# S5 recurrence inside the retention's tile loop: column tile by column tile, with its operators and u kept in DRAM, and the GLU after the retention

## The chip, the cores and the metric

The kernel runs on the 8 cores of one Trainium2 chip. Every core executes the same program on its own share of the tokens; no core waits for another for data. The metric is the device time of the slowest core, in microseconds (us).

## What is computed

One layer of a hybrid decoder. The input projection gives u (for the S5 head group) and q, k, v, g (for the retention head group). The parts that the change touches are these:

```
lam_bar = exp(lam * dt);  b_bar = (lam_bar - 1) / lam * b
bu = einsum(u, b_bar)                      # 64 groups of 16 channels, 64 complex states each
xs = scan over positions of  x = lam_bar * x + bu        (first x: the given state)
y  = Re(einsum(xs, c)) + d * u
y  = gelu(y);  y = y * sigmoid(y @ w_glu + b_glu)
...
o, ret = retention_chunked(rotary(q), rotary(k), v, ret0)   # 8 heads of 128
ret_out = silu(g) * group_norm(o)
x = x + concat(y, ret_out) @ w_out
x = x + (silu(gate) * up) @ w_ffn_out      # gate, up = rms_norm(x) @ w_ffn_in
```

Outputs are the tokens after a last norm, and the last S5 and retention states.

## The kernel before, in words

Each core holds 17 tiles of 128 tokens: 8 "prefix" tiles, whose only use is the state before its own half of the sequence, 8 own tiles, and one tile with 16 decode sequences of 8 tokens. The program is a row of blocks; all engines meet between two of them. Within a block each engine has its own instruction list, in an order written out by hand, and semaphores tie the lists together.

*Block 1, the norm, the u projection and the S5 operators (up to L720 or so).* ScalarE, VectorE and TensorE each walk a loop over a step t. In step t ScalarE takes the square sum of tile t (`norm_act_head`, L338), VectorE makes the scale and the scaled tile `hb` (L317 to L324), TensorE transposes it (`turn`, L405), ScalarE copies the transposed halves to `ring` (L525), SP stores them to `hT_d`. TensorE multiplies three tiles at a time with `wblk` to give u (`project`, L418; three or two column tiles of u in a step), and ScalarE and VectorE take turns to evict them to `uT` in SBUF (L534, L722). In some steps VectorE builds one column tile of the operators `Wop` (in steps `W_AT`; TensorE transposes it one step later, L437, ScalarE evicts it, L547) and of `Cop` (in steps `C_AT` = 9 to 20). The order in a step of ScalarE is: head of tile t, copies of tile t-1, evictions of u, and last the eviction of `Wop`, which TensorE makes at the end of its own step t-1.

*Still block 1, the recurrence.* When all of u stands in SBUF, VectorE computes the table of rotations E8c and E8s (a chain of `cmul`, L119 to L128) and then walks four pairs of column tiles. TensorE gives the inputs of the states (`state_in`, L459: 64 matmuls of 32 rows each, four row groups side by side) for the prefix and for the own tokens, ScalarE evicts them to `wzp`, `wzr` and `wzs`, VectorE turns them, scans them (L789), turns them back into `Xb`; TensorE makes y from `Kop`, `Cop` and `Xb` (`out`, L476 and L482), VectorE adds d*u (L801), and ScalarE applies the gelu (L575).

*Block 2, the GLU (L854 to L903).* 24 groups of 8 matmuls (L881), sigmoid on ScalarE, product on VectorE. The loads of the retention's weights and tables, and a memset of `qm` on GpSimd (L857), stand in this block too.

*Block 3, the retention (L905 to L1262).* Four head pairs hp, 17 tiles t each: steps n = 17 hp + t, 0 to 67, and two more. In step n TensorE does, in this order: `kv_proj` of tile n (L996, 16 matmuls of 512 columns); for the tile before, p = n-1, when it is not a prefix tile, the transposes of q and k (L1045, L1047); half of `qg_proj` of tile n (L1011); scores of p (L1056); the other half; the transpose of the result of o = n-2 (L1066); the sum k^T v of p (L1078); the output of p (L1091, L1097). VectorE does: rotary of q of p (L1204 to L1207), group norm of o (L1233 to L1245), the mask of p's scores (sT, L1253), rotary of k of n. In the eight prefix steps of a head pair TensorE has only `kv_proj` and L1078, and one product for the sample state (L1025), whose sum VectorE makes (L1214).

*Block 4, output projection and FFN.* SP waits until the last state outputs are stored, then loads the residual `xn`; TensorE starts with `mixT` times `wo` (L1344) in four PSUM banks and then needs VectorE's addition to `xn` (L1390). The rest is FFN (L1367, L1380), which the change does not touch.

Of the kernel before, what the change touches and what calls it, by code (L numbers as in the profile page):

```python
# [36 lines left out]
def build():  # L37
    nc = bass.Bass("TRN2", target_bir_lowering=False)
    es = ExitStack()
    with es:  # L40
# [19 lines left out]
        s5i = din("s5i", [128, 16, 2, 32])  # L60
        r0 = din("r0", [16, 8, 128, 128])
        cosd = din("cosd", [NT, 128, 64])
        sind = din("sind", [NT, 128, 2, 64])
# [8 lines left out]
        s5s_o = dout("s5s", [128, 16, 2, 32])  # L72
        retp_o = dout("retp", [8, 128, 128])
        rets_o = dout("rets", [16, 8, 128, 128])
        hT_d = nc.dram_tensor("hT_d", [NT, 128, 16, 128], BF16).ap()

# [13 lines left out]
        cf = keep("cf", [128, 16, 32])  # L90
        (DT, A_, TH, EA, U0, F1, SN, CS, LR, LI, KR, KI, T0, T1, DEN, T2) = [cf[:, i, :] for i in range(16)]
# [46 lines left out]
        wkv = [at(base + 34816 + 16384 * i, "wkv%d" % i, [128, 16, 512], BF16) for i in range(2)]  # L138
        wqg = [at(base + 16384 + 51200 * i, "wqg%d" % i, [128, 16, 512], BF16) for i in range(2)]
        room["at"] = 83968  # L140
        wo = [at(base + 16384 + 32768 * i, "wo%d" % i, [128, 16, 1024], BF16) for i in range(2)]
        cos_t = sb("cos_t", [128, NT, 64])
        sin_t = sb("sin_t", [128, NT, 2, 64])
# [17 lines left out]
        sg, gs = pair("sg", [128, 256]), pair("gs", [128, 256])  # L161
# [7 lines left out]
        vm = sb("vm", [128, 2, 16, 128], BF16)  # L169
        r0f = [sb("r0f0", [128, 16, 128]), at(gam_base, "r0f1", [128, 16, 128])]  # L170
        r0b = sb("r0b", [128, 2, 16, 128], BF16)

        s_tab = sem("ret_tables")
        s_kvw = [sem("wkv%d_in" % i) for i in range(2)]
        s_qgw = [sem("wqg%d_in" % i) for i in range(2)]
# [10 lines left out]
        s_wo = [sem("wo%d_in" % i) for i in range(2)]  # L186
        NTIL = 4 * NT

        def load_two(g, hp, dst, s_w, offs):
            for i, off in enumerate(offs):  # L190
                c0 = off + hp * 256
                g.dma_start(out=dst[hp % 2][:, :, i * 256:(i + 1) * 256],
                            in_=w_in[:, c0:c0 + 256].rearrange("(k p) c -> p k c", p=128)).then_inc(s_w[hp % 2], 16)

        def load_kv(g, hp):
            load_two(g, hp, wkv, s_kvw, (2048, 3072))
# [21 lines left out]
        def kth(n):  # L218
# [3 lines left out]

        room["at"] = 0
        uT = sb("uT", [128, 8, 8, NCH], BF16)
        Wop = sb("Wop", [128, 8, 8, 2, 128], BF16)
        Cop = sb("Cop", [128, 32, 9, 2, 32], BF16)
        mark1 = room["at"]  # L230
        wblk = [sb("wblk%d" % i, [128, 16, 128], BF16) for i in range(8)]
        LPr = sb("LPr", [128, 32, 9])
        LPi = sb("LPi", [128, 32, 9])
        Bb = sb("Bb", [128, 32, 2, 16])
        Bp = sb("Bp", [128, 8, 2, 4, 32], BF16)
        pr = [sb("pr%d" % i, [128, 4, 9, 16]) for i in range(4)]
        bst_t = at(base + 67584, "bst_t", [128, 32, 2, 16])
        xa = [at(base + 86016 + 8192 * i, "xa%d" % i, [128, D]) for i in range(2)]
# [4 lines left out]
        Kop = at(base + mark1, "Kop", [128, 8, 8, 128], BF16)  # L243

        room["at"] = mark1 + 16384
        E8c = sb("E8c", [128, 32, TC])
        E8s = sb("E8s", [128, 32, TC])
        Rt = sb("Rt", [128, 32, TC])
        L8 = sb("L8", [128, 5, 32])
        R8, C8, S8, L8r, L8i = [L8[:, i, :] for i in range(5)]  # L250
        Xb = sb("Xb", [128, 2, 8, 144], BF16)
        ysb = [sb("ysb%d" % i, [128, 432]) for i in range(2)]
        rt2 = sb("rt2", [128, 2, 8, TC])
        carry = sb("carry", [128, 2, 8])
        ctm = sb("ctm", [128, 2, 8])
        s5pf = sb("s5pf", [128, 2, 32])
        s5i_t = at(gam_base, "s5i_t", [128, 16, 2, 32])
        rt1 = at(gam_base + 4096, "rt1", [128, 2, 8, TC])
        wzp = at(mix_base, "wzp", [128, 2, 2, 8, TC])
        wzr = at(mix_base + 8192, "wzr", [128, 2, 2, 8, TC])  # L260
        wzs = at(mix_base + 16384, "wzs", [128, 2, 8, 16])
        yS = at(mix_base + 18432, "yS", [128, 8, 8, 144], BF16)
        TS = [(0, 3), (3, 6), (6, 8)]
        wg, s_wg = at(base + 51200, "wg", [128, 8, 1024], BF16), sem("wg_in")

        s_id, s_lam, s_gam, s_misc, s_bc, s_s5i = [sem(x + "_in") for x in ("id", "lam", "gam", "misc", "bc", "s5i")]
# [5 lines left out]
        s_u, s_uev = sem("u_mm"), [sem("u_ev%d" % i) for i in range(2)]  # L272
        s_zero, s_Bq, s_Bp, s_Cop, s_wt, s_wev, s_k, s_kz, s_kev, s_ops = [sem(x) for x in (
            "ops_zeroed", "Bq_done", "Bp_done", "Cop_done", "W_tr", "W_ev", "K_mm", "K_zeroed", "K_ev", "ops_steps")]
        s_si, s_sev, s_xb, s_y, s_yd, s_gl, s_z, s_wf, s_fino = [sem(x) for x in (
            "state_mm", "state_ev", "Xb_done", "y_mm", "y_sum", "gelu", "s5_steps", "wz_used", "fin_out")]
# [10 lines left out]
        def u_view(g, ct):  # L287
            nt = min(3, NT - g * 3)
            return (uT[:, ct, :, g * 48:g * 48 + nt * 16].rearrange("p t (l c) -> p l t c", c=16),
                    ps[ct % 4][:, 0:nt * 128].rearrange("p (l t c) -> p l t c", t=8, c=16))  # L290
# [57 lines left out]
        with nc.Block(no_gpsimd_drain=True) as block:  # L348
# [47 lines left out]
            def _(pe):  # L396
# [67 lines left out]
                def out(cp):  # L464
                    pe.wait_ge(s_xb, cp + 1)
                    if cp == 0:
                        pe.wait_ge(s_kev, 8)
# [1136 lines left out]
```

## Time and profile before

| | us |
|---|---|
| three runs | 2167.1, 2167.2, 2229.35 (median 2167.2) |
| the profiled execution | 2169.71 |
| its span on the slowest core, core 0 | 2168.2 |
| span of the other cores | 2156.3 to 2165.5 |
| TensorE busy (PE) | 1843.8, 85% |
| VectorE busy (DVE) | 900.1, 42% |
| ScalarE busy (ACT) | 443.4, 20% |
| GpSimd busy (POOL) | 278.9, 13% |

The busy time of an engine is summed over stages that have different limits, so that it has to be read stage by stage. "PEclk" is the granted clock of TensorE as a share of 2.4 GHz. Times of instructions are of one execution on core 0, and 1.5 us of the execution lie outside the span.

### The profile page before, as it was taken

The numbers are of one execution on the slowest core, as the hardware profiler recorded it, in microseconds if no ns is written. First come the engines' busy times: TensorE is split into PE (matmuls) and PEld (weight loads), VectorE is DVE, ScalarE is ACT, GpSimd is POOL, SyncE is SP. The second block draws the span as 40 slices with busy tenths as digits, with TensorE's granted clock in tenths as the row PEclk, the third lists the DMA queues.
The fourth block names the chain that finished last, engine by engine and source line by source line (L and its number), as shares of the span: only waits on it lengthen the run. The fifth ranks groups of instructions, "written<-read, shape, count | busy, mean of one in ns | idle before, by whom it ended". The sixth has DMA issues, their size and how long they took to land.

```text
span 2168.2 us, 32554 instructions; the slowest of 8 cores (2156.3 to 2168.2 us)
## 1 busy us (share of the span) xinstructions
PE 1843.8 (85%) x11909; PEld 1014.6 (47%) x12000; DVE 900.1 (42%) x1706; ACT 443.4 (20%) x1063; POOL 278.9 (13%) x267
## 2 busy tenths in 40 slices
PE   1789333179989898977999999999999999999997
PEld 1456222144444444433455565466456546645653
DVE  6488888853545455531342311311321131131127
ACT  3454321133323232320230000000000000000014
POOL 3002000011222322230101111011011101101100
PEclk9999555589999999988999999999999999999999
DMA  9652000668559493929638686097368619727704
GB/s 213 150 168 93 2 1 1 77 133 176 109 129 184 119 195 105 200 51 262 59 60 77 90 84 61 15 122 66 33 96 80 59 19 117 71 28 99 76 6 170
DMA packets 287835, 209.17 MB, mean 96 GB/s; under 512 B 204192, under 2 KB 254752, under 8 KB 283968
## 3 DMA queue, kind: packets, MB, share of 16 engines
q0 software_dynamic: 242176, 100.67, 41.4%
q1 hardware_dynamic: 45504, 106.42, 16.3%
q8 instruction: 99, 1.62, 0.3%
q14 instruction: 56, 0.46, 0.1%
HBM read 279.91 MB, written 27.82 MB: 142 GB/s over the span
## 4 chain that ended last, share of the span: by engine, by line
PE 71%; DMA 3%; ACT 1%; issue 1%; DVE 1%; DVEq 0%; SPq 0%; another core or an unknown queue 0%; ACTq 0%; POOL 0%; POOLq 0%
PE ps L1367 32%; PE ps L1380 16%; PE ps L996 10%; PE ps L1344 5%; PE ps L1011 5%; DMA rets<-r0f 2%; DMA xn<-xs 1%; PE ps L1094 1%; ACT mixT L1172 0%; DMA hTc<-hT_d 0%; PE ps L1091 0%; PE ps L312 0%; PE ps L1025 0%; PE ps L1066 0%; PE ps L1078 0%
## 5 line engine op out<-in xcount | busy, mean ns | idle before, releaser
L1367 PE MATMUL ps<-mixT,wgu 128*128 128x384 bf16 x4224 | 687.7, 326 | 1.5 <-ACT mixT L344 1.3
L1367 PEld LDWEIGHTS ps<-mixT,wgu 128*128 128x128 bf16 x4224 | 413.1, 98 | 275.1 <-issue 1.8
L1380 PE MATMUL ps<-w,actT 128*128 128x512 bf16 x1551 | 340.1, 379 | 12.2 <-DVE actT L1421 10.8
L1421 DVE TENSOR_TENSOR actT<-sil,ps 128x384 bf16<-128x384 f32 x132 | 73.1, 554 | 610.8 <-ACT sil L1462 610.8
L1390 DVE TENSOR_TENSOR xn<-xn,ps 128x512 f32<-128x512 f32 x252 | 171.4, 687 | 274.6 <-PE ps L1380 176.8
L996 PE MATMUL ps<-wkv,hTc 128*128 128x512 bf16 x1059 | 247.8, 384 | 6.6 <-PEq L853 2.2
L1462 ACT ACTIVATE sil<-ps 128x384 f32<-128x384 f32 x132 | 64.9, 491 | 901.1 <-PE ps L1367 901.1
L1380 PEld LDWEIGHTS ps<-w,actT 128*128 128x128 bf16 x1584 | 154.6, 98 | 197.1 <-issue 11.6
L1324 POOL DMA_DIRECT2D wgu<-w_f x88 | 100.6, 1149 | 633.3 <-PE ps L1367 555.8
L996 PEld LDWEIGHTS ps<-wkv,hTc 128*128 128x128 bf16 x1088 | 104.9, 99 | 127.2 <-issue 13.0
L1344 PE MATMUL ps<-wo,mixT 128*128 128x512 bf16 x563 | 129.6, 389 | 14.4 <-DVE xn L1390 11.7
L418 PE MATMUL ps<-ring,wblk 128*128 128x384 bf16 (+1 forms) x768 | 124.5, 323 | 15.1 <-DMA wblk<-w_in 13.2
L459 PE MATMUL ps<-uT,Wop 32*128 32x144 bf16 (+1 forms) x1024 | 30.4, 302 | 122.9 <-ACT wzs L565 74.1
L1011 PE MATMUL ps<-wqg,hTc 128*128 128x512 bf16 x564 | 132.3, 379 | 0.6
L418 PEld LDWEIGHTS ps<-ring,wblk 128*128 128x128 bf16 x768 | 75.6, 100 | 59.4 <-issue 20.1
L1344 PEld LDWEIGHTS ps<-wo,mixT 128*128 128x128 bf16 x576 | 57.1, 100 | 84.4 <-issue 21.2
L459 PEld LDWEIGHTS ps<-uT,Wop 32*128 32x128 bf16 x1024 | 26.5, 134 | 126.6 <-issue 126.4
L1011 PEld LDWEIGHTS ps<-wqg,hTc 128*128 128x128 bf16 x576 | 53.6, 98 | 52.9 <-issue 0.2
L405 PE MATMUL ps<-ident,hb 128*128 128x128 bf16 x272 | 21.6, 243 | 53.7 <-DVE hb L324 52.2
L1147 ACT ACTIVATE kx<-ps,kdec_t 128x128 f32<-128x128 f32 x136 | 43.1, 371 | 111.9 <-PE ps L996 111.8
L1204 DVE TENSOR_TENSOR rA<-kx,cos_t 128x256 f32<-128x256 f32 x68 | 31.8, 468 | 81.0 <-ACT kx L1147 80.7
L476 PE MATMUL ps<-uT,Kop 128*128 128x288 bf16 (+2 forms) x136 | 24.9, 323 | 34.1 <-DVE Xb L837 34.0
(206 smaller groups left out, 1539.5 us busy)
## 6 DMA issues: line engine op xcount, KB each, us to landing
wgu<-w_f POOLq DMA_DIRECT2D x88, 512.0 KB, 10.5
hTc<-hT_d SPq DMA_DIRECT2D x68, 512.0 KB, 4.9
w<-w_f POOLq DMA_DIRECT2D x11, 2048.0 KB, 18.9
xa<-xs SPq DMA_DIRECT2D x17, 1024.0 KB, 9.0
xn<-xs SPq DMA_DIRECT2D x3, 3072.0 KB, 38.7
y<-yo SPq DMA_DIRECT2D x18, 512.0 KB, 2.8
hT_d<-ring SPq DMA_DIRECT2D x17, 512.0 KB, 10.4
wkv<-w_in POOLq DMA_DIRECT2D x8, 1024.0 KB, 25.1
```

The source lines that it names most:

```text
L418: ins = pe.matmul(ps[m % 4][:, 0:nt * 128], wblk[ct][:, k, :], ring[g % 2][:, 0:nt, k, :], start=(k == 0), stop=(k == 15))
L459: ins = pe.matmul(ps[q][:, r * 256:r * 256 + cn], Wop[Q, ct, 7 - i, r, :], uT[Q, ct, i, c0:c0 + cn], start=(i == 0), stop=(i == 7), tile_p ...
L996: ins = pe.matmul(ps[n % 2][:], hTc[n % 4][:, k, :], wkv[hp % 2][:, k, :], start=(k == 0), stop=(k == 15))
L1011: ins = pe.matmul(ps[2 + m % 2][:], hTc[n % 4][:, k, :], wqg[hp % 2][:, k, :], start=(k == 0), stop=(k == 15))
L1147: ins = a.activation(out=kx[n % 2][:, x * 128:(x + 1) * 128], in_=ps[n % 2][:, x * 128:(x + 1) * 128], func=AF.Copy, scale=kdec_t[:, t, h: ...
L1324: g.dma_start(out=wgu[fc % 3][:, :, x, :], in_=w_f1[:, c0:c0 + 128].rearrange("(k p) c -> p k c", p=128)).then_inc(s_wgu[fc % 3], 16)
L1344: ins = pe.matmul(ps[n % 4][:], mixT[:, k, ri * 128:(ri + 1) * 128], wo[hf][:, k, cb * 512:(cb + 1) * 512], start=(k == 0), stop=(k == 15))
L1367: ins = pe.matmul(ps[pb + x][:, 0:cn], wgu[fc % 3][:, k, x, :], h2T[:, k, c0:c0 + cn], start=(k == 0), stop=(k == 15))
L1380: ins = pe.matmul(ps[4 + cb][:], actT[k][:, ri * 128:(ri + 1) * 128], w2[:, k, cb * 512:(cb + 1) * 512], start=(k == 0), stop=(k == G - 1))
L1390: v.tensor_tensor(out=xn[:, ri, c0:c0 + 512], in0=xn[:, ri, c0:c0 + 512], in1=ps[bank][:], op=ALU.add).then_inc(s_out, 1)
L1421: v.tensor_tensor(out=actT[fi][:, c0:c0 + cn], in0=sil[n % 2][:], in1=ps[(n % 2) * 2 + 1][:, 0:cn], op=ALU.mult).then_inc(s_act, 1)
L1462: a.activation(out=sil[n % 2][:], in_=ps[(n % 2) * 2][:, 0:384], func=AF.Silu).then_inc(s_sil, 1)
```

## The change

The recurrence leaves block 1, and the GLU block goes away. In detail:

- **Block 1.** u is evicted by ScalarE alone to a ring `uring` and stored to `uT_d`; `Wop`, `Cop` and `Kop` go through rings of two and are stored to DRAM, as are E8c and E8s and a new operator `DD` (d as three diagonal bfloat16 matrices, made by GpSimd). `C_AT` becomes 3, 5, ..., 17. In ScalarE's step t the evictions of `Wop` and `Kop` now come first, before the head of tile t. SP waits for all stores at the end.
- **Block 3.** All S5 work is spread over the steps n: column tile ct has steps 8ct to 8ct+10. A new function `recurrence(n)` stands in each list: on TensorE after L1078 of the step, on ScalarE and VectorE at the end of a step. `state_in` now has two row groups side by side and an ordering wait between its halves (r = 0 and r = 2 of n % 8); y is made at r = 4 (thirds 0 and 1, of column tile ct-1) and r = 6 (third 2); the sample tokens have one row group at a time, 64 matmuls of 16 columns. The products of d*u are three more matmuls per third of a tile, and gelu reads PSUM and writes `mixT`. VectorE's arrays have half the size, since a column tile is handled alone.
- The projections share three PSUM banks instead of four, scores share a bank with the transposes; cos and sin come tile by tile; `wqg` and the masked v (`vm`) have smaller buffers; sample states go two a step in steps t = 2 to 5.
- **GLU** behind the last retention step, in the same block, in place in `mixT`, in 3 groups of 384 tokens; the last eight products of VectorE wait for all matmuls of their group. The last sample states are placed between the first GLU groups. `wo` (first half) is loaded after the last projection.

```diff
@@ ScalarE, block 1
                 for t in range(22):
+                    if t - 2 in W_AT:
+                        ct = W_AT.index(t - 2)
...
+                        for r in range(2):
+                            a.wait_ge(s_wt, 2 * ct + r + 1)
+                            a.activation(out=Wop2[ct % 2][:, :, r, :],
...
+                    if t - 2 in C_AT:
+                        ct = C_AT.index(t - 2)
+                        a.wait_ge(s_k, ct + 1)
...
                     if t < NT:
                         a.wait_ge(s_xa[t % 2], 16 * (t // 2 + 1))
                         norm_act_head(a, t, xa[t % 2][:], hb[t % 2][:], n1)
                     if 0 < t <= NT:
                         turned_out(t - 1)
                     u_out(t - 1)
@@ TensorE, block 1, at the end of step t
+                    if t - 1 in C_AT:
+                        ct = C_AT.index(t - 1)
+                        pe.wait_ge(s_Cop, ct + 1)
+                        pe.wait_ge(s_wev, 2 * ct + 2)
+                        for q in range(4):
+                            for r in range(2):
+                                ins = pe.matmul(ps[4 + ct % 2][q * 32:(q + 1) * 32, 0:256], ...
+                        ins.then_inc(s_k, 1)
@@ TensorE, block 3
+                def recurrence(n):
+                    ct, r = divmod(n, 8)
+                    if ct < 8 and r == 0:
+                        pe.wait_ge(s_wop, 16 * (ct + 1))
...
+                        state_in(ct, slice(0, 8), 128).then_inc(s_sa, 1)
+                    if ct < 8 and r == 2:
+                        pe.wait_ge(s_ea, ct + 1)
+                        state_in(ct, slice(8, 16), 128).then_inc(s_so, 1)
+                    done = s5_out_at(n)      
...
+                    if ct < 8 and r == 6:
+                        for q in range(4):
+                            for x in range(2):
+                                for i in range(8):
+                                    pe.matmul(ps[X5[1]][:, c0:c0 + 16], Wop[Q, 7 - i, x, :], uT[ct % 2][Q, 16, i, :], ...
@@ SP, block 3
+                    ct, r = divmod(n - 10, 8)
+                    if r == 0 and 0 <= ct < 7:
+                        sp.wait_ge(s_ss, ct + 1)
...
+                        operators(ct + 1)
```

VectorE's `recurrence(n)`, with r = (n - 2) % 8: r = 0 makes Rt and 4 products; r = 1 makes 2 sums and a pair of scans; r = 2 an end state, a pair of scans, an end state; r = 3 has 4 products; r = 4 has 2 sums and a pair of scans; r = 5 is like r = 2; r = 6 has 2 products and 1 difference for `Xb`; r = 7 has 2 products, 1 sum, and the sample states with 10 small instructions. Each product, sum or difference is one instruction on 128 x 512 float32 elements, each scan one on 128 x 256.

## Rows read from the trace of the kernel before

**Rows 1.** Busy time by stretch: us, PE, PEld, DVE, ACT, POOL, PEclk, DMA share, GB/s
```profile
223.00:454.00 231.00, 70.48 (x1736) 49.05 (x1736) 195.04 (x357) 47.64 (x153) 3.16 (x3) 0.58 0.16 22
489.00:966.00 477.00, 427.85 (x2331) 212.55 (x2376) 235.23 (x596) 158.18 (x501) 123.45 (x138) 0.96 0.66 140
```

**Rows 2.** Timeline of PE in block 1: start, us, instruction [idle before it]
```profile
93.21 1.06 PE L405 MATMUL ps<-ident,hb 128*128 128x128 bf16 x16
...
149.08 1.46 PE L405 MATMUL ps<-ident,hb 128*128 128x128 bf16 x16 [2.92 <-DVE hb L324]
...
159.44 1.06 PE L405 MATMUL ps<-ident,hb 128*128 128x128 bf16 x16
...
187.44 1.06 PE L405 MATMUL ps<-ident,hb 128*128 128x128 bf16 x16
```

**Rows 3.** Timeline of all engines, one step of block 1
```profile
129.04 1.06 PE L437 MATMUL ps<-ident,Bp 128*128 128x128 bf16 x16
...
131.57 1.91 ACT L338 ACTIVATE hb<-xa 128x2048 bf16<-128x2048 f32 x1
...
135.51 0.15 DVE L317 TENSOR_SCALAR small<-small 128x1 f32<-128x1 f32 x1 [0.17 <-DVE Bp L695]
...
139.02 1.05 PE L405 MATMUL ps<-ident,hb 128*128 128x128 bf16 x16
```

**Rows 4.** Timeline of DVE, first and last instruction around the table E8
```profile
223.15 0.49 DVE L735 TENSOR_TENSOR cf<-cf 128x32 f32<-128x32 f32 x2
...
249.93 1.23 DVE L739 COPY Rt<-L 128x2048 f32<-128x2048 f32 x1
```

**Rows 5.** Timeline of PE, the recurrence while the clock is full
```profile
305.75 0.54 PE L476 MATMUL ps<-uT,Kop 128*128 128x432 bf16 x3
...
309.61 0.90 PEld L459 LDWEIGHTS ps<-uT,Wop 32*128 32x128 bf16 x64
309.61 1.07 PE L459 MATMUL ps<-uT,Wop 32*128 32x128 bf16 x64
```

**Rows 6.** Groups of instructions: busy us, mean ns of one | idle before
```profile
L735 DVE TENSOR_TENSOR rt<-wzr,E8s 128x1024 f32<-128x1024 f32 x16 | 19.6, 1224 | 1.2
L789 DVE TENSOR_TENSOR_SCAN wzr<-Rt,wzr 128x512 f32<-128x512 f32 x16 | 19.6, 1224 | 1.7
L900 DVE TENSOR_TENSOR mixT<-yS,sg_t 128x432 bf16<-128x432 bf16 (+1 forms) x24 | 13.3, 558 | 21.7 <-ACT sg_t L892 21.7
L575 ACT ACT_TABLE_LOAD x1 | 1.3, 1283 | 3.0 <-DVE ysb L801 3.0
```

**Rows 7.** Timeline of one own-tile step of the retention, PE and DVE
```profile
678.19 0.28 PE L1045 MATMUL ps<-ident,qh 128*128 128x128 bf16 x2
...
680.60 0.42 DVE L1253 TENSOR_TENSOR sT<-ps,mask_t 128x256 bf16<-128x256 f32 x1 [2.08 <-PE ps L1056]
...
681.84 0.43 DVE L1207 TENSOR_TENSOR kh<-rA,rB 128x256 bf16<-128x256 f32 x1
...
682.88 0.22 PE L1091 MATMUL ps<-vh,sT 128*128 128x128 bf16 x1 [0.51 <-ACT mixT L1172]
...
683.56 0.43 DVE L1204 TENSOR_TENSOR rA<-qx,cos_t 128x256 f32<-128x256 f32 x1 [1.29 <-ACT qx L1183]
...
684.96 0.42 DVE L1207 TENSOR_TENSOR qh<-rA,rB 128x256 bf16<-128x256 f32 x1
...
686.67 0.27 PE L1045 MATMUL ps<-ident,qh 128*128 128x128 bf16 x2
```

**Rows 8.** Timeline of PE in a prefix step
```profile
739.81 3.62 PE L996 MATMUL ps<-wkv,hTc 128*128 128x512 bf16 x16
```

**Rows 9.** Timeline between the retention and the output projection
```profile
958.38 0.28 PE L1066 MATMUL ps<-ident,ro 128*128 128x128 bf16 x2 [3.30 <-ACT ro L1169]
...
966.67 16.68 PE L1344 MATMUL ps<-wo,mixT 128*128 128x512 bf16 x63 [1.97 <-PEq L905]
...
973.80 0.38 SPq L1304 DMA_DIRECT2D xn<-xs  x1
...
995.05 5.14 PE L1344 MATMUL ps<-wo,mixT 128*128 128x512 bf16 x13 [11.70 <-DVE xn L1390]
```

More of the change, by code:

```diff
@@ L221, in kth @@
             return hp * 16 + t
[L226 to L236, printed above, removed]
@@ L242, in build @@
         cst_t = at(gnw_base, "cst_t", [128, 32, 2, 16])
[L243 to L266, printed above, removed]
+        s_id, s_lam, s_gam, s_bc = [sem(x + "_in") for x in ("id", "lam", "gam", "s5_tables")]
         s_xa = [sem("xa%d_in" % i) for i in range(2)]
@@ L374, in _ @@
+                for i in range(6):
+                    sp.wait_ge(s_hst[i], 16 * (3 if i < 5 else 2))
+                sp.wait_ge(s_esp, 48)
             @block.gpsimd
@@ L711, in state_out_op @@
                     v.wait_ge(s_Cop, ct + 1)
-                for t in range(22):
+                for t in range(18):
                     if t < NT:
@@ L907, in _, with operators, turns @@
             def _(sp):
-                for n in range(1, NTIL):
-                    hp, t = tile(n)
-                    if n >= 4:
+                def operators(ct):
+                    sp.dma_start(out=Wop[:].rearrange("p n r s -> p (n r s)"), in_=Wop_d[ct].rearrange("p n r s -> p (n r s)")
+                                 ).then_inc(s_wop, 16)
+                    sp.dma_start(out=uT[ct % 2][:].rearrange("p l t c -> p (l t c)"), in_=uT_d[ct]).then_inc(s_u2[ct % 2], 16)
+                def turns(ct):
+                    sp.dma_start(out=E8[ct % 2][:].rearrange("p r j t -> p r (j t)"), in_=E8_d[ct]).then_inc(s_e8[ct % 2], 16)
@@ L911, in _ @@
+                tile_in(1)
+                operators(0)
+                tile_in(2)
+                turns(0)
+                tile_in(3)
+                states(0)
+                states(1)
+                turns(1)
+                outputs(0)
+                for n in range(4, NTIL + 4):
+                    if n < NTIL:
+                        hp, t = tile(n)
                         sp.wait_ge(p_kvp, n - 3)
+                        sp.wait_ge(d_k, n - 3)
                         if real(n - 4):
@@ new lines, in _ @@
+                wait_evicted(pe, NTIL + 4 * NR - 1)
+                for n in range(24):
+                    c0, cn = FT[n // 8]
+                    if n >= 4:
+                        pe.wait_ge(s_gs, n - 3)
+                    for k in range(8):
+                        ins = pe.matmul(ps[n % 4][:, 0:cn], wg[:, k, n % 8 * 128:n % 8 * 128 + 128], mixT[:, k, c0:c0 + cn],
+                                        start=(k == 0), stop=(k == 7))
+                    ins.then_inc(s_gm, 1)
+                    if n < 8:
+                        sample_state(3, n)
@@ new lines, in put, with turn_half @@
+                def put(out, x):
+                    v.wait_ge(s_z, z.n)
+                    z.on(v.tensor_copy(out=out, in_=x))
+                def turn_half(ct, wz, half):
+                    ec, es_ = [E8[ct % 2][:, r].unsqueeze(1).broadcast_to([128, 2, 4, TC]) for r in range(2)]
+                    if half == 0:
+                        tt(rt1[:], wz[:, 1], es_, ALU.mult)
+                        tt(rt2[:], wz[:, 0], es_, ALU.mult)
+                        tt(wz[:, 0], wz[:, 0], ec, ALU.mult)
+                        tt(wz[:, 1], wz[:, 1], ec, ALU.mult)
+                    else:
+                        tt(wz[:, 0], wz[:, 0], rt1[:], ALU.add)
+                        tt(wz[:, 1], wz[:, 1], rt2[:], ALU.subtract)
```

915 lines of the change are left out of this document (516 added, 399 removed).

## The prediction

> **What bounds the kernel now.** I read the busy time by stretch first. Between 223 and 454 us stands a stretch of 231 us in which VectorE is busy for 195.0 and TensorE for 70.5, at a granted clock of 0.58 [rows 1]: this is the recurrence, bound by VectorE's chain. Between 489 and 966 us, the retention, TensorE is busy for 427.9 of 477 us and VectorE for 235.2 [rows 1]: TensorE sets the pace, and VectorE has over 200 us free. So the change moves VectorE's work under TensorE's. The question is what TensorE's part of that work costs where TensorE is the bound, and what the move does to block 1. For these I read timelines, since there the order of a single step decides.
>
> **Block 1 with the new order.** Before, turn 6 starts at 93.21 and turn 16 at 187.44 [rows 2]: 9.4 us a step, with TensorE nearly always busy. ScalarE could take the head of tile t while TensorE was still in step t-1. Now each of ScalarE's steps from 4 on begins with an eviction of what TensorE does last in its step t-1 (`Wop` for even t, `Kop` for odd t). The head follows, and TensorE's turn t needs it. So the head's chain no longer lies under TensorE's work. Its length: TensorE's last transposes end at 129.04 + 1.06 = 130.10, the eviction is over and the square starts at 131.57, thus 1.5 us; square and its sum take 2.2 us; from the start of VectorE's scale to the turn it is 139.02 - 135.51 = 3.5 us [rows 3]. Sum 7.2 us in which TensorE stands still, every step. I take an eviction of `Kop` as equal.
>
> TensorE's step itself: 10.36 us for a turn with three blocks of u after a pause of 2.92 us, 149.08 to 159.44 [rows 2]. The turn there takes 1.46 us instead of 1.06: it runs at the lower of the two levels, and with 7 us of pause I assume this for every step. Steps 6 to 15 have seven times three blocks and three times two blocks (2.6 us less each), 95.8 us, and five `Wop` transposes (0.9 each) and five `Kop` products (0.35 each), 6.3 us. With 10 x 7.2 us of chain this makes 174 us instead of 94.2. Steps 4 and 5 partly stand behind the load of the u weights anyway, so turn 6 comes 9 us later. Turn 16 starts at 93 + 9 + 174 = 276 us.
>
> From there VectorE is last: one `Wop` and one `Cop` step, 12 us, then the table E8, which runs from 223.15 to 249.93 [rows 4], 26.8 us, plus 1.5 for five small new instructions: 316 us. TensorE's last u projections end near 309. Storing the 2 MB of E8 I put at 7 us, and the block ends. Then the memset of `qm` and two issued loads on GpSimd, 6 us, which had the GLU as cover and now have none. First `kv_proj` at **330 us** instead of 489: **159 us gained** of the 266 that stood between VectorE's end of u and that point.
>
> **TensorE's part of the recurrence, now at full clock.** 64 state matmuls with four row groups take 1.07 us [rows 5]. With two row groups I take twice the 0.9 us of their loads and 0.25 us for the ordering wait, 2.05 us, twice per column tile. For sample tokens one row group loads 64 times; 16 loads of a group in 0.90 us are 56 ns each [rows 5], so 3.6 us, with three ordering waits 4.4 us. No row shows 16-column matmuls in sequence: half of it (the load hidden) and 6.8 us (twice the load) are the ends. y: one column tile takes from 305.75 to 309.61, 3.86 us [rows 5], and the three diagonal products are 3456 columns, at the 432 columns in 180 ns of that row 1.44 us: 5.3 us. Sum 13.8 us, times 8 = **110 us**. u is now read in runs of 16 elements; no row shows this. I take nothing for it, and 60 us as the upper end (state and y operands at half speed).
>
> **What hides, what is added.** In an own-tile step TensorE waits 0.51 us for `mixT` [rows 7]; S5 work stands ahead of that wait in half of the steps, which hides 8 us, and 3 us hide in the steps behind the sample tile. Against this stands VectorE. Its loop back to TensorE runs: transposes at 678.19, scores, mask at 680.60, rotary of k, over at 682.27; rotary of q from 683.56 to 685.38, then the next transposes [rows 7]. That is 4.08 + 0.1 + 1.82 + 0.1 = 6.1 us, and the new slice R lies between the two rotaries. The sizes of R: 1024 elements take 1.224 us and follow each other in 1.33, so 512 take 0.69 and 0.8; a scan of 512 takes 1.224 us [rows 6], a pair of 256 then 1.6 us. For n % 8 = 0 to 7, R is 2.7, 5.4, 3.75, 3.2, 3.5, 3.2, 3.5, 3.3 (sum 28.6). TensorE's step is 8.0 us plus S5 work (2.05, 0, 2.05, 0, 3.5, 0, 6.1, 0), at least the 8.48 from 678.19 to 686.67 [rows 7]. A step lasts as long as the longer of the two loops: 10.1, 11.5, 10.1, 9.3, 11.5, 9.3, 14.1, 9.4 = 85.2 for eight. TensorE alone would have 5.5 us less, so VectorE adds 5.5 x 4.5 = **25 us** over 36 own-tile steps. In prefix steps TensorE needs 3.57 us and S5 work of 1.7 on average [rows 8], VectorE 1.3 + 3.6: TensorE leads, except where two sample sums a step (0.7 each) stand behind R and TensorE waits for them, about 4 us for each of three head pairs, 12 us. SP can load the next `Wop` only when the sample matmuls are done, and TensorE needs it one step later; where this falls in prefix steps, above all behind a state store in SP's queue, I put 10 us. Retention: 110 - 11 + 25 + 22 = **146 us longer**.
>
> Gelu now alternates with silu on ScalarE. A table load takes 1.28 us [rows 6]; 16 places with two loads at most are 41 us on an engine that is busy for 158 of 477 us [rows 1], and it comes after the evictions that others wait for. I cost it at nothing. The Trainium skill (ScalarE: Activation LUTs, "Table sets: the hidden batching unit") asks to batch by set, with about 2.7 us a load; by its figure it would be 86 us, still below ScalarE's free time, and the trace shows half that price. Nothing of the sum rests on it.
>
> **The end.** Before, the last transpose is at 958.38 and the output projection at 966.67: 8.0 us from TensorE's end [rows 9]. After, that stretch holds the GLU: 24 x 1.28 us = 30.7, 2 us to start, 1.8 for the sample sums, and the last eight products, which wait for all matmuls: 558 ns each, overlapped 0.5 [rows 6], so 4 us, with sigmoid and meeting 1.5: 40 us, **32 longer**. The load of `xn` was issued 7.1 us after the first L1344 and released TensorE at 995.05 [rows 9]; the state stores it waits for are now done under the GLU, so **7 us are gained**. Then 20 us of waiting for `xn` stay.
>
> **Sum.** -159 + 146 + 32 - 7 = +12 us on the profiled execution's 2169.7, thus 2182; the median lies 2.5 us below the profiled one: **2180 us**, no change that a measurement can tell (2% is 43 us, about what this kernel's runs can show).
>
> **Rivals.** *The slices fill TensorE's holes.* The retention has 477 - 428 = 49 us in which TensorE is idle [rows 1]. Should S5 work lie in all of them, and should VectorE's extra not show (its slices then fall beside waits), the retention grows by 61 us instead of 146: 2095 us, faster. Against it: a third of these holes are waits behind which the S5 work stands too late, and in half of the steps there is none to fill them. 0.15. *Block 1 keeps its overlap.* If ScalarE's new order did not hold up the head, block 1 would end near 245 us: 2095 too. The order of the diff leaves no way around it that I can see: 0.07. *VectorE becomes the bound*, the other side: if small pieces cost more than their share (waits between them, ports, ScalarE late), so that R is 5 us on average instead of 3.6, then own-tile steps follow 6.1 + R = 11.1 us and prefix steps with 6.3 us outlast TensorE's 5.3. It decides from R above 4.1, TensorE's mean step less 6.1. Steps of at least 11.1 add 6.6 us per eight, 30 us over own tiles, and the prefix tiles 32 us: about 2240 us. For it: no step has slack in both loops. 0.18. *TensorE reads short runs slowly*, the 60 us above: 2240 us, 0.05. *It does not take the recurrence off the path at all*, that is, each slice stays serial (229 us of VectorE instead of 146): near 2265 us, 0.03, since TensorE has its own work in each step.
>
> **How the numbers follow.** My sum has 0.52; the errors of its unshown terms (sample matmuls 2 to 7 us, operator loads, clock) are some 30 us to each side. The range goes from the faster rivals to the slower one, **2095 to 2250**. Faster by over 2% 0.22, within 2% 0.52, slower 0.26.
>
> **What the new profile should show.** Block 1: pauses of about 7 us before each turn from 4 on, "DVE hb" named, granted clock well below 0.98, turn 16 near 276, first `kv_proj` near 330. Retention: 620 us long, own steps of 9.3 to 14 us, the waits for q's rotary named where n % 8 = 1, S5 matmuls of 110 us in all. GLU to output projection 40 us, then 20 us for `xn`. I would be wrong if turns follow each other in 10 us, if TensorE's S5 pieces take half or double, or if loads of operators hold each column tile.

## Result, and the profile after the change

The changed kernel takes 2230.3 us (median) beside 2169.4 us of the kernel before: ratio 1.028, 95% interval [1.0257, 1.0304], slower. I had said 2180 us and no change. One execution of each kernel was disturbed (2428.1 us, with four cores at a granted clock of 0.86, and 2229.35 us) and is, like such executions of the runs below, in no ratio; the others took 2227.8 to 2230.3 and 2167.1 to 2171.7 us.

The profiled execution has a span of 2226.3 us on core 3 (before: 2168.2 us on core 0). The busy time by stretch, of the changed kernel, answers to [rows 1]: block 1 from its first turn to the retention's first projection, then the retention to its last transpose and a little beyond. The columns are those of [rows 1].

```profile
23.10:355.40 332.30, 180.60 (x1233) 117.79 (x1234) 172.44 (x270) 111.18 (x178) 24.24 (x15) 0.80 0.59 150
355.40:999.60 644.20, 552.10 (x4624) 291.43 (x4624) 400.47 (x1020) 219.71 (x620) 123.67 (x157) 0.92 0.58 147
```

The stretch of 231 us that VectorE had nearly alone is gone, as it should be. But TensorE stands idle for 152 us of block 1, and its granted clock is 0.80 there (0.96 before the change, from 23 to 223 us); in the retention it is 0.92, where it was 0.96. The first projection starts at 355.4 us, not at 330 us. The timeline of TensorE in block 1 of the changed kernel, beside [rows 2], shows why:

```profile
108.82 1.06 PE L498 MATMUL ps<-ident,Bp 128*128 128x128 bf16 x16
116.97 1.87 PE L465 MATMUL ps<-ident,hb 128*128 128x128 bf16 x16 [7.09 <-DVE hb L351]
118.62 9.91 PE L478 MATMUL ps<-ring,wblk 128*128 128x384 bf16 x48
128.46 0.41 PE L508 MATMUL ps<-Cring,Bq 128*32 128x256 bf16 x8
...
300.19 1.86 PE L465 MATMUL ps<-ident,hb 128*128 128x128 bf16 x16 [7.09 <-DVE hb L351]
```

The number in brackets is the time for which TensorE stood still. Turn 6 is at 116.97, turn 16 at 300.19, and a pause of 7.1 to 7.5 us stands before each of the eleven turns from the one to the other. ScalarE's side of the step that starts at 116.97 is the row that names the cause: its eviction of `Kop` waits 12.50 us for TensorE's last product of the step, and only behind it comes the Square of the next tile.

```profile
129.00 1.54 ACT L560 ACTIVATE Kring<-ps 32x256 bf16<-32x256 f32 x4 [12.50 <-PE ps L508]
130.56 1.91 ACT L365 ACTIVATE hb<-xa 128x2048 bf16<-128x2048 f32 x1
```

In the retention I read the waits of TensorE in the changed kernel, from 355 to 998 us (what it waited for: us in all, times, the longest), and the groups of its instructions in the same stretch:

```profile
PE ps L1061 <- DVE qh L1277: 29.5, 21, 3.2
...
PE ps L1080 <- ACT ro L1230: 17.3, 8, 3.3
PE ps L974 <- DMA uT<-uT_d: 16.2, 3, 9.1
PE ps L1108 <- ACT mixT L1233: 9.4, 17, 0.8
PE ps L958 <- DVE r0f L1284: 4.7, 5, 2.5
...
PE ps L934 <- DMA cs_t<-csd: 2.6, 1, 2.6
PE ps L974 <- PE ps L974: 2.0, 13, 0.2
```

```profile
L934 PE MATMUL ps<-wkv,hTc 128*128 128x512 bf16 x1088 | 266.2, 402 | 24.5 <-POOL mhalf L864 21.6 <-DMA cs_t<-csd 2.6
L945 PE MATMUL ps<-wqg,hTc 128*128 128x512 bf16 x576 | 138.2, 388 | 0.0
L974 PE MATMUL ps<-uT,Wop 32*128 32x128 bf16 x1024 | 41.1, 238 | 18.6 <-DMA uT<-uT_d 16.2 <-PE ps L974 2.0
...
L1036 PE MATMUL ps<-uT,Wop 32*128 32x16 bf16 x512 | 17.5, 165 | 3.6
```

The same two projections in the kernel before, which were not among its rows (the records of some are missing, the mean is what counts):

```profile
L996 PE MATMUL ps<-wkv,hTc 128*128 128x512 bf16 x1059 | 247.8, 384 | 6.6 <-PEq L853 2.2 <-DMA hTc<-hT_d 1.4 <-issue 1.3
L1011 PE MATMUL ps<-wqg,hTc 128*128 128x512 bf16 x564 | 132.3, 379 | 0.6
```

Taken from the timeline row by row (each group from its start to the start of the next, waits apart), the retention is 642.3 us from the first projection to the last transpose, against 469.2 us: 173.2 us more.

| term | before | after | difference |
|---|---|---|---|
| recurrence's products on TensorE | 0 | 106.6 | +106.6 |
| the 68 + 36 projections, same work | 362.0 | 387.9 | +25.9 |
| waits for q's rotary (`qh`) | 2.5 | 29.5 | +27.0 |
| waits for loads (`uT`, `cs_t`, `hTc`) | 1.4 | 18.8 | +17.4 |
| waits for sample sums, and their products' time | 4.9 | 12.1 | +7.2 |
| waits between row tiles | 0 | 1.9 | +1.9 |
| waits for `mixT` | 17.8 | 9.4 | -8.4 |
| rest | | | -4.4 |

The wait for `qh` in the changed kernel, in all engines' timeline of one step (VectorE's slice stands between the two rotaries, rows of it left out):

```profile
426.69 0.42 DVE L1277 TENSOR_TENSOR kh<-rA,rB 128x256 bf16<-128x256 f32 x1
...
427.04 1.48 DVE L1290 TENSOR_TENSOR rt<-wzr,E 128x512 f32<-128x512 f32 x2
...
432.16 0.42 DVE L1274 TENSOR_TENSOR rA<-qx,cs_t 128x256 f32<-128x256 f32 x1 [0.31 <-DVE s5i_t L1384]
...
434.01 0.37 PE L1061 MATMUL ps<-ident,qh 128*128 128x128 bf16 x2 [3.15 <-DVE qh L1277]
```

VectorE's slices themselves, from the end of k's rotary to the start of q's with waits for other engines taken out, are 2.7, 5.5, 4.1, 3.4, 3.7, 3.4, 3.4 and 3.7 us for n % 8 = 0 to 7, in the mean of the steps ahead of an own tile: 29.9 us for eight.

The end, TensorE's timeline of the changed kernel, answers to [rows 9]:

```profile
997.72 0.37 PE L1080 MATMUL ps<-ident,ro 128*128 128x128 bf16 x2 [3.30 <-ACT ro L1230]
999.65 2.72 PE L1130 MATMUL ps<-mixT,wg 128*128 128x384 bf16 x8 [1.56 <-ACT mixT L1163]
...
1039.03 16.49 PE L1523 MATMUL ps<-wo,mixT 128*128 128x512 bf16 x64 [4.56 <-PEq L758]
1055.88 4.48 PE L1523 MATMUL ps<-wo,mixT 128*128 128x512 bf16 x20 [0.36 <-DVE xn L1569]
```

GLU and handover take 41.3 us from the last transpose (8.3 before), and `xn` releases TensorE 16.9 us after the output projection's start, where it was 28.4. So in spans: the first projection 133.8 us earlier, the retention 173.2 longer (to the last transpose's start), the end 33.0 longer, `xn` 11.5 shorter, the rest 2.7 shorter: +58 us.

### The profile page after: what moved, and what is told of

The parts are those of the page before. It is cut to its first block, busy times and chain, and to the rows that moved or that the text cites. A ratio compares the mean times of both kernels' runs of the same rounds, so it can differ in the third digit from the quotient of the medians.

```text
span 2226.3 us, 34663 instructions; the slowest of 8 cores (2214.3 to 2226.3 us)
## 1 busy us (share of the span) xinstructions
PE 1932.3 (87%) x12584; PEld 1062.0 (48%) x12584; DVE 897.5 (40%) x1821; ACT 478.6 (21%) x1085; POOL 277.5 (12%) x292
## 4 chain that ended last, share of the span: by engine, by line
PE 52%; DMA 1%; ACT 0%; issue 0%; DVE 0%; DVEq 0%; ACTq 0%; SPq 0%
PE ps L1546 31%; PE ps L1559 15%; PE ps L1523 5%; DMA xn<-xs 1%; PE ps L339 0%; DVE actT L1600 0%; ACT sil L1641 0%; ACT sqs L1648 0%; DVEq L1473 0%; ACT mixT L371 0%; DVE xn L1569 0%; ACT small L1655 0%; DVE small L1614 0%; DVE small L1617 0%; DVEq L1599 0%
## 5 line engine op out<-in xcount | busy, mean ns | idle before, releaser
L934 PE MATMUL ps<-wkv,hTc 128*128 128x512 bf16 x1088 | 266.2, 402 | 24.5 <-POOL mhalf L864 21.6
L465 PE MATMUL ps<-ident,hb 128*128 128x128 bf16 x272 | 31.7, 308 | 151.3 <-DVE hb L351 150.0
L478 PE MATMUL ps<-ring,wblk 128*128 128x384 bf16 (+1 forms) x768 | 142.2, 351 | 1.9 <-ACT uring L539 1.9
L945 PE MATMUL ps<-wqg,hTc 128*128 128x512 bf16 x576 | 138.2, 388 | 0.0
L478 PEld LDWEIGHTS ps<-ring,wblk 128*128 128x128 bf16 x768 | 81.8, 108 | 57.8 <-issue 25.0
L465 PEld LDWEIGHTS ps<-ident,hb 128*128 128x128 bf16 x272 | 27.6, 142 | 154.5 <-issue 154.5
L1274 DVE TENSOR_TENSOR rA<-kx,cs_t 128x256 f32<-128x256 f32 x68 | 32.0, 471 | 95.5 <-ACT kx L1208 92.3
L974 PE MATMUL ps<-uT,Wop 32*128 32x128 bf16 x1024 | 41.1, 238 | 18.6 <-DMA uT<-uT_d 16.2
L1187 ACT ACTIVATE qkT<-ps 128x512 bf16<-128x512 bf16 x36 | 21.5, 598 | 150.6 <-PE ps L1063 150.6
## 6 DMA issues: line engine op xcount, KB each, us to landing
wkv<-w_in POOLq DMA_DIRECT2D x8, 1024.0 KB, 17.4
```

What stands on the lines that cost most here:

```text
L465: ins = pe.transpose(ptb[:, kk * 128:(kk + 1) * 128], hb[t % 2][:, k * 128:(k + 1) * 128], ident[:])
L478: ins = pe.matmul(ps[m % 4][:, 0:nt * 128], wblk[ct][:, k, :], ring[g % 2][:, 0:nt, k, :], start=(k == 0), stop=(k == 15))
L934: ins = pe.matmul(ps[j % 3][:], hTc[n % 4][:, k, :], wkv[hp % 2][:, k, :], start=(k == 0), stop=(k == 15))
L945: ins = pe.matmul(ps[j % 3][:], hTc[n % 4][:, k, :], wqg[:, k, :], start=(k == 0), stop=(k == 15))
```

## Experiments

Each ran beside the kernel before on the same chip; ratios are to that kernel's runs. "The changed kernel" is the one of the diff, at 1.028.

| run | ratio | 95% interval |
|---|---|---|
| changed kernel | 1.028 | [1.0257, 1.0304] |
| evictions last | 0.9743 | [0.9724, 0.9763] |
| kernel before, evictions first | 1.0219 | [1.0205, 1.0233] |
| slices early | 1.0145 | [1.013, 1.016] |
| few products | 1.0114 | [1.0093, 1.0134] |
| few products, slices early | 0.9895 | [0.9877, 0.9912] |
| short slices | 1.0136 | [1.0116, 1.0156] |
| GpSimd later | 1.0261 | [1.0247, 1.0275] |
| start in another order | 1.0297 | [1.0269, 1.0325] |
| all four edits | 0.9583 | [0.9566, 0.9599] |
| two of them | 0.9581 | [0.9566, 0.9597] |

**Evictions last.** The changed kernel with ScalarE's order of a step turned.

```diff
 for t in range(22):
-    if t - 2 in W_AT: ... (two evictions of Wop)
-    if t - 2 in C_AT: ... (four evictions of Kop)
     if t < NT: norm_act_head(...)
     if 0 < t <= NT: turned_out(t - 1)
     u_out(t - 1)
+    if t - 2 in W_AT: ...
+    if t - 2 in C_AT: ...
```

> The changed kernel with one edit in the first block: ScalarE's evictions of the input operator and of the short kernel stand behind its own share of the step (norm head, turned tile, u), where they stood ahead of it. Theory (a lockstep: the next tile's Square waits behind TensorE's operator work of the step before): the 16 waits of 7.1 to 7.5 us (150 us in all) shrink below 1.5 us each, turn 16 comes at 205 to 220 us instead of 300, the clock stays high, and the time falls by 80 to 95 us, to 2135 to 2150 us, about 0.985 to 0.99 of the kernel before. Rival (VectorE's products or ScalarE's own load of evictions already fill a step): waits of 3 to 5 us stay, and no more than 50 us come back, 2180 us or more.

Measured: 0.9743, from 1.028, thus some 116 us back, more than the 80 to 95 expected. This edit alone makes the changed kernel faster than the kernel before. TensorE's timeline of this run, and below it ScalarE's, show turns without a pause, and the Square now under TensorE's blocks of u (131.75 to 139.64):

```profile
130.86 1.06 PE L465 MATMUL ps<-ident,hb 128*128 128x128 bf16 x16
131.75 7.96 PE L478 MATMUL ps<-ring,wblk 128*128 128x384 bf16 x48
139.64 0.41 PE L508 MATMUL ps<-Cring,Bq 128*32 128x256 bf16 x8
...
184.26 1.06 PE L465 MATMUL ps<-ident,hb 128*128 128x128 bf16 x16
```

```profile
130.67 1.94 ACT L555 ACTIVATE Wring<-ps 128x1024 bf16<-128x1024 bf16 x2
132.49 1.91 ACT L365 ACTIVATE hb<-xa 128x2048 bf16<-128x2048 f32 x1
```

Turn 16 comes at 184.26 us instead of 300.19, even ahead of the 205 to 220 of my expectation and of 187.44 in the kernel before [rows 2]: I had kept the start's delay and part of the low clock, and both went with the pauses. Three blocks of u take 7.96 us here, at a granted clock of 1.00; behind a pause they take 8.8 to 10.1 us. The rival, that VectorE fills the step anyway, falls: the waits left from turn 4 on are 0.7 to 1.1 us. The gain of block 1, the first projection at 238.2 instead of 355.4, is 117 us. The retention took 652.5 us in this profiled execution, 10 more than in the changed kernel (6 for loads, 4 for slower projections); the execution as a whole took 2123.6 us where the two that its ratio also rests on took 2112.7 and 2113.5, so these 10 us may be its own and no effect of the edit.

**The kernel before, with evictions first.** The same edit the other way, in the kernel that has nothing else of the change.

```diff
 for t in range(22):
+    if t - 2 in W_AT: ... (two evictions of Wop)
     if t < NT: norm_act_head(...)
     if 0 < t <= NT: turned_out(t - 1)
     u_out(t - 1)
-    if t - 2 in W_AT: ...
```

> The kernel before with one edit: ScalarE's evictions of the input operator, one every second step, stand ahead of the next tile's Square, where the changed kernel has them. Nothing of the recurrence moves. Theory (the place alone makes the lockstep): TensorE pauses 7.1 to 7.5 us ahead of every second turn from turn 4 to turn 16, the turns behind the pauses run at the low clock, and the time rises by 40 to 60 us, to 2210 to 2230 us. Rival (the pauses came from the doubled operator work of each step, not from the place): VectorE's and ScalarE's slack swallows the wait, pauses stay under 3 us, and the time is within 15 us of 2169 us.

Measured: 1.0219, some 48 us slower. Its TensorE timeline:

```profile
94.06 1.86 PE L405 MATMUL ps<-ident,hb 128*128 128x128 bf16 x16 [7.08 <-DVE hb L324]
...
232.41 1.86 PE L405 MATMUL ps<-ident,hb 128*128 128x128 bf16 x16 [7.01 <-DVE hb L324]
```

Seven pauses, one ahead of every second turn, and turn 16 at 232.41 instead of 187.44. The place of an eviction in ScalarE's program is enough for the lockstep; the doubled operator work is not needed for it.

**Slices early.** The changed kernel with VectorE's slice moved in the retention's loop.

```diff
     (rotary of q, stats and gate product of tile n-2)
+    recurrence(n)
     (masked scores of tile n-1, rotary of k)
-    recurrence(n)
     (sample sums)
```

> The changed kernel with one edit in the retention block: VectorE's slice of the recurrence stands between the gate product and the masked scores, where it stood behind the rotation of k. Theory (the slice delays the rotation of the next q, and TensorE waits for it): the waits for qh fall from 29.5 us to under 6 us, the masked scores stay in time since VectorE idles there 2 to 3.8 us, and 25 to 35 us come back, 2195 to 2205 us. Rival (TensorE only waits elsewhere: for the masked scores or the rotated k): what qh loses, sT or kh gains, and the time stays within 8 us of 2228 us.

Measured: 1.0145, some 29 us back, inside the expected 25 to 35. TensorE's waits in the retention of this run:

```profile
PE ps L1108 <- DVE sT L1423: 4.3, 3, 2.1
...
PE ps L1061 <- DVE qh L1277: 2.7, 1, 2.7
PE ps L1092 <- DVE kh L1277: 2.4, 2, 1.6
```

The wait for `qh` falls from 29.5 to 2.7 us, about what it was before the change (2.5); 6.7 us turn up at the scores and at k. The retention takes 612.1 us.

**Short slices.** The changed kernel with VectorE's slice cut down where it stands.

```diff
-    ec, es_ = [E8[...][:, r] ... broadcast_to([128, 2, 4, TC])]
+    ec, es_ = [E8[...][:, r, :, 0:8] ... broadcast_to([128, 2, 4, 8])]
     (turns on those columns; scans on x[:, 0:32])
-    tt(rt1[:], wzr[:, 0], ec, ALU.mult)      # turn back, r == 6
-    tt(rt2[:], wzr[:, 1], es_, ALU.mult)
     ... (the same two left out in r == 7)
```

> The changed kernel with VectorE's slices cut short in the retention block: turns on 8 of 64 columns, scans on 32 of 256, the turn back left out (the recurrence's output is thereby another); all waits and all products of TensorE stay. It is what the slices cost in all. Theory (their length costs the q waits and part of the low clock): the waits for qh fall from 29.5 us to under 6 us, and 25 to 45 us come back, 2183 to 2203 us. Rival (the waits come from something else, ScalarE's evictions of the states first of all): 10 us at most, 2218 us or more.

Measured: 1.0136, some 31 us, retention 609.3 us. So moving the slice gives nearly what cutting it where it stands gives (612.1 us): most of what the slices cost hung on their place. What their length still costs in the better place has no run of its own; the 6.7 us at the scores and at k are the waits that show it. The wait for `qh` is still 8.1 us here, above the 6 of my expectation.

**Few products.** The changed kernel with most of TensorE's new products left out.

```diff
-    for i in range(8):        # states: 64 products to 8
+    for i in (7,):
...
-    (y: all lags of Kop, three DD, all Cop products)
+    pe.matmul(ps[bank][...], Kop[:, 0, :], own[:, t0:t1], start=True, stop=True)
```

> The changed kernel with most of the recurrence's products left out in the retention block: one of eight terms of the states' inputs and of the sample part, one of all terms of y; waits, evictions and VectorE's slices stay (the recurrence's output is thereby another). The kept pieces hold about 10 us of the 108 us. Theory (TensorE is the bound and the pieces lie on the path in full): the retention falls by 80 to 98 us, and the waits for qh grow by under 15 us; 2135 to 2150 us. Rival (VectorE's slices set the step wherever a piece stands): the waits for qh and for the evicted states grow by 50 us or more, and the time is 2180 us or more.

Measured: 1.0114; the retention fell to 603.3 us. By the timeline the kept pieces take 27.2 us (the sample part 10.1 with 8 of its 64 products left per column tile), so 79 us of products were taken out (I had counted on 98), and 39 us came back. By the time this is the rival, by the wait for `qh`, which grew by 12.0 us and not by 50, it is the theory; it settles neither. TensorE's waits in this run:

```profile
PE ps L1050 <- DVE qh L1266: 41.5, 29, 3.3
...
PE ps L958 <- DVE r0f L1273: 14.4, 14, 3.4
```

The wait for `qh` is 12.0 us longer than in the changed kernel, for `r0f` 9.7, for loads 4.4, and the unchanged projections take 395.3 us instead of 387.9: 7.4 us more, at a granted clock of 0.90 in the retention instead of 0.92. These are 34 of the 40 us that did not come back. So about half of the products' time had covered waits that now stand open. The next run checks that.

**Few products, slices early.** Both edits.

> Most of the recurrence's products left out, as in the run with few products, and VectorE's slice ahead of the masked scores, as in the run with early slices (the recurrence's output is another than the reference's). It asks why 79 us of products left out gave back only 39 us. Theory (TensorE's products hid part of VectorE's slices: once they are gone, TensorE waits for qh, 41.5 us, and for the sample sums, 14.4 us, in their place): with the slices out of the way of qh both waits fall under 12 us together, and the retention takes 535 to 550 us against 603 us with the slices late. Rival (what came back late was lost to the clock or to ScalarE's evictions, whatever the place of the slices): 570 us or more.

Measured: 0.9895, retention 559.9 us, midway between the two (535 to 550, 570 or more), so that the time does not decide. TensorE's waits in this run:

```profile
PE ps L1081 <- DVE kh L1266: 9.6, 6, 2.4
PE ps L1097 <- DVE sT L1412: 9.4, 5, 3.8
...
PE ps L1050 <- DVE qh L1266: 2.6, 1, 2.6
```

The waits for `qh` and `r0f` are down to 3.7 us together, as the theory said, but TensorE now waits 19.0 us for the scores' mask and for k, which stand behind the slice. Against the run with early slices alone, 78 us of products were worth 52 us. I read this as two loops, TensorE's and VectorE's, of nearly the same length in many steps, so that neither engine is "the bound" alone; no run shows it step by step.

**GpSimd later.** The changed kernel; GpSimd's clearing of the rings and its diagonals wait for `Bq`.

```diff
+    g.wait_ge(s_Bq, 1)
     g.memset(Cop2[:], 0.0).then_inc(s_zero, 1)
```

> The changed kernel with one edit in the first block: GpSimd waits for the widened input vectors before it clears the rings and builds the diagonals of D (all but the clearing of Bp and Bq), which it did from 26 to 42 us beside VectorE's copies. Theory (GpSimd's work slows VectorE's instructions beside it: the copy into Bq took 6.5 us in the changed kernel, 0.16 to 0.19 us in the kernel before): the copies into Bq take under 0.5 us, turns 2 on come 10 to 12 us earlier, and the time falls by 8 to 12 us, to 2216 to 2220 us. Rival (the slowing moves with GpSimd's work onto the first operators, or the turns are held by the transfers of the weights): 3 us at most.

(The slow copies are those into `LPr` and `LPi`, not into `Bq` as I wrote.) Measured: 1.0261, an interval that overlaps the changed kernel's. Timelines of VectorE and of GpSimd in the changed kernel, then of VectorE and of GpSimd in this run:

```profile
27.13 6.55 DVE L632 COPY LPr<-cf 128x32 f32<-128x32 f32 x1
```

```profile
26.07 3.96 POOL L438 MEMSET Cring<- 128x4608 bf16 x1
```

```profile
25.99 0.16 DVE L633 COPY LPr<-cf 128x32 f32<-128x32 f32 x1
...
43.05 2.40 DVE L661 TENSOR_TENSOR pr<-Bb,LPr 128x512 f32<-128x512 f32 x1
```

```profile
41.23 1.80 POOL L440 MEMSET Kring<- 128x2048 bf16 x1
43.00 1.89 POOL L444 TENSOR_TENSOR DDf<-ident_f,dsm_t 128x1024 f32<-128x1024 f32 x1
```

The copy is 0.16 us again, and turn 2 comes 13 us earlier (41.58 against 54.57). But GpSimd's work now lies beside the first operator, where a product takes 2.40 us and 0.69 is usual, and turn 16 is only 5.9 us earlier (294.25; in the runs that leave block 1 as the change has it, turn 16 lies between 298.3 and 303.0). The rival holds: the slowing moved. The products that lie beside GpSimd's clearing (41.23 to 43.03) kept their 0.69 us; the slow ones lie beside its products and casts.

**Start in another order.** The changed kernel, retention block.

```diff
-    tile_in(1)
     operators(0)
+    tile_in(1)
...
-    pe.wait_ge(g_qm, 2)
...
-    load_qg(g, 0)
     (memsets of qm and mhalf)
+    g.wait_ge(p_kvp, 1)
+    load_qg(g, 0)
```

> The changed kernel with the start of the retention block in another order: the first operator and u are requested ahead of the second tile, GpSimd clears its buffers first and requests the q and gate weights (2 MB) only when the first projection is done, and TensorE's first projection waits for no cleared buffer. Theory (TensorE's start is held by the clearing, its first state product by what is ahead of u in the queues): the first projection starts 5 to 6 us after the block's start instead of 6.8, the first waits for u fall from 16 us to under 6 us, and 6 to 14 us come back. Rival (the same bytes have to land before tile 3 whatever their order, DMA share 0.84 over the first 85 us): waits for hTc take the place of those for u, and no more than 3 us come back.

Measured: 1.0297, nothing gained. TensorE's timeline of this run beside that of the changed kernel, in this order:

```profile
350.01 4.98 PE L935 MATMUL ps<-wkv,hTc 128*128 128x512 bf16 x16 [18.06 <-DMA cs_t<-csd]
357.95 2.73 PE L975 MATMUL ps<-uT,Wop 32*128 32x128 bf16 x64 [2.97 <-DMA uT<-uT_d]
...
379.51 5.30 PE L935 MATMUL ps<-wkv,hTc 128*128 128x512 bf16 x16 [4.52 <-DMA cs_t<-csd]
```

```profile
355.38 4.93 PE L934 MATMUL ps<-wkv,hTc 128*128 128x512 bf16 x16 [21.55 <-POOL mhalf L864]
369.43 3.93 PE L974 MATMUL ps<-uT,Wop 32*128 32x128 bf16 x64 [9.12 <-DMA uT<-uT_d]
```

(The 0.84 in my expectation is the granted clock of the first 85 us; the DMA share there was 0.95.) The first projection starts 5.4 us earlier; 2.6 of these are block 1's, whose end came earlier in this execution (first load of the retention issued at 346.00, where it was 348.62). Waits for u are 6.2 us shorter in all, but waits for tiles behind the start are 14.1 us, where they were 2.6. That the bytes which have to land first are the limit, and not their order, fits this: the rival holds, and the theory falls.

**All four edits, and two of them.**

> All four edits together in a kernel that computes the whole: ScalarE's evictions last, GpSimd's work after the widened vectors, VectorE's slice ahead of the masked scores, the start of the retention block in the new order. Theory (the four are independent, each in its own stretch): 110 + 10 + 30 + 8 us less than the changed kernel, 2060 to 2080 us, about 0.955 of the kernel before. Rival (the first block, now almost all VectorE, takes back what the others give, or the clock does): 2095 us or more.

> The changed kernel with two edits alone: ScalarE's evictions last in the first block, VectorE's slice ahead of the masked scores in the retention block; GpSimd's work and the start of the retention block stay as the change has them. It asks whether the other two edits of the kernel with all four carried anything. Theory (they carried nothing: alone they gave 3 us and nothing): turn 16 at 184 us, the first projection at 238 us, the retention in 612 us, 2070 to 2085 us, within 0.3% of the 0.958 of all four. Rival (without them the first turns and the loads cost again what the turns' waits hid before): 2090 us or more.

Measured: 0.9583 and 0.9581. Both lie in the expected ranges. Evictions last and slices early carry all of it; the other two carry nothing that can be measured. The busy time by stretch of the kernel with two edits, for block 1 and the retention, beside the first fence of this part:

```profile
23.10:233.90 210.80, 149.00 (x1233) 101.18 (x1234) 172.04 (x270) 111.86 (x178) 24.24 (x15) 0.95 0.97 237
233.90:848.80 614.90, 544.35 (x4623) 290.80 (x4624) 408.74 (x1020) 218.13 (x618) 122.47 (x155) 0.92 0.65 153
```

Block 1 is 121 us shorter with the same work of every engine. This kernel, the change with two blocks of code in another place, is 4.2% faster than the kernel before.

## Why the prediction was wrong

Most mechanisms came as forecast; the forecast of no change failed because four terms of the sum were too small, by 57 us together: the start of block 1 (15), TensorE's own part of its steps (9), the projections of the retention at a lower clock, which had no term (26), and the loads (7). All other terms together gave back 11. By its own steps:

- **The lockstep of block 1** was right: 7.2 us per step forecast, 7.1 to 7.5 measured, and shown in both directions by moving the evictions in either kernel. The start of it was wrong: I put turn 6 at 102 us, it was at 117. Turn 3 was already 12.0 us late (63.09 us, before the change 51.13), since VectorE's first instructions ran beside GpSimd's new work; the sum had nothing for this. The other 3 us are steps 4 and 5. With GpSimd's work moved, 6 of the 15 us came back. In the run with evictions last, GpSimd's work is where the change has it, and yet turn 6 stands at 95.30 (93.21 before the change): without the pauses the late start is lost in the wait for the u weights.
- **TensorE's own step** was mis-sized: 174 us forecast for steps 6 to 15, 183.2 measured, of which 72.3 are pauses, as forecast, and 111.0 TensorE's work, where I had 102. I took the turn after a pause of 2.92 us as the model and read its 1.46 us as the lower level. It was so only in part: behind 7 us the turn takes 1.86 us, the three blocks of u 8.8 to 10.1 us where the model had 9.3, and two blocks 7.2 where it had 6.5.
- **The tail of block 1** was right: 40 us from turn 16 to VectorE's end forecast, 39.8 measured; store and start 14 us forecast, 15.4 measured. The first projection came at 355.4 instead of 330: -134 us where I had -159.
- **TensorE's part of the recurrence** was right in sum, 110 us forecast and 106.6 measured. Its parts were off: the sample part 2.6 us per column tile, not 4.4; the states 5.1, not 4.1, since one of their two passes takes 2.3 us at the full clock and up to 3.9 behind a wait; y 5.7, not 5.3, all of it in the diagonal products (1.85, not 1.44). The 60 us for short runs of u did not come.
- **VectorE's loop** was right: 25 us forecast, 27.0 more of waits for `qh`, and the run with early slices gives 29 us back by the place alone. The slices were 29.9 us for eight steps, where I had 28.6. Sample sums were 7 us, not 12.
- **The rest of the retention** was where the sum failed most. The same projections took 25.9 us longer at a lower clock (402 ns a product against 384, 388 against 379); the sum had nothing for it, only "some 30 us to each side" for three errors together. The loads cost 17.4 us, not 10. Waits of 7.1 us for u at two column tiles (716.2 and 871.4 us, the loads issued behind a state store) are the ones I had forecast; 11.7 us stand at the start of the block (9.1 for u, 2.6 for a tile's table), where I had none. Retention +173 instead of +146.
- **The table loads of gelu and silu** cost nothing that can be seen, as forecast: 24 loads of 1.28 us stand in the retention, and TensorE's waits for ScalarE there are no longer in sum than before (`ro` 17.3 us after 15.7, `mixT` 9.4 after 17.8, `qkT` 3.9 after 4.0).
- **The end** was near: 33.0 longer (32 forecast), `xn` 11.5 us gained (7).

By term: block 1 +25 us, retention +27, `xn` -4.5, the rest near -2: 46 us on top of the forecast 12. The range held the time; the verdict it leaned to did not come. "VectorE becomes the bound", my slow rival, gave a similar time, 2240 us (by its own steps it should have added 7 us for eight own-tile steps, not 6.6, which moves it by 2 to 4 us), but its condition did not come: it needed slices above 4.1 us on average, and they were 3.7, close to the 3.6 of the sum.

What stays open: why the projections keep a lower clock in the retention even when the waits for `qh` are gone (384.8 us in the run with early slices, 362.0 before the change). In the changed kernel about 7 of its 25.9 us lie in the first 85 us, where the waits for loads are and the granted clock is 0.84 (1.00 before the change); for the rest no run tells the causes apart. That more idle time goes with a lower clock is seen in the run with few products (0.90 against 0.92), but it does not say which waits count.

## What to carry to other kernels

On an engine that works in order, an instruction that waits for the end of another engine's step must not stand ahead of the work that this engine's next step needs: here the evictions of two operators in another place were worth 116 us, nearly twice what the whole change lost. When work is moved under a bound engine, ask first where in each engine's loop its pieces stand, then how long they are: VectorE's slice cost 29 us more in one place than in the other. And price the clock: each pause of 7 us cost its own length and some 2.5 us of slow work behind it (111.0 us of TensorE's work in ten steps, 86 with evictions last).

## What the runs showed of the hardware

- GpSimd's work beside VectorE stretched single VectorE instructions far beyond their size: a copy of 128x32 took 6.55 us instead of 0.16, a product of 128x512 2.40 us instead of 0.69. It was not all of GpSimd's work: VectorE's products kept their 0.69 us beside its clearing (7.78 us long in the kernel before, at 38.45) and were stretched beside its products and casts. The slow copy began beside a clearing and ended at 33.68 us, with GpSimd's first product (33.63).
- Behind a pause of 7 us a step began at the low clock: 16 transposes in 1.86 us instead of 1.06, then 48 products in 8.8 to 10.1 instead of 8.0. Over the step from 116.97 to 128.87 us the mean granted clock was 0.77, so that the low level held for somewhat under half of it.
- 64 products of 32x16, one row tile at a time, take 2.6 us with three waits of 0.15 us between row tiles, 41 ns for each product in the mean, and 64 of 32x128 in two row tiles take 2.3 us with one such wait, all with the moving operand in runs of 16 elements. With 8 of the 64 small products left, the part still took 1.3 us.
